# Constants on ScalarE's queue, a result stored in three pieces, and a next layer's slab that waits for returned rows

**Profiler page.** The page is one execution under the profiler, slowest core; times in us unless marked ns, Lnnn a source line. Parts: engine busy times, 40 slices in busy tenths (PEclk is TensorE's granted clock), DMA queues, the critical chain, the costliest instruction groups (busy, mean ns, idle before and its releaser), DMA issues.

```text
span 1735.3 us, 25338 instructions
## 1 busy us (share of the span) xinstructions
PE 1617.6 (93%) x10042; PEld 918.4 (53%) x10042; DVE 813.2 (47%) x1820; ACT 444.5 (26%) x1030; POOL 254.3 (15%) x334
## 2 busy tenths in 40 slices
PE   5999999999999989999879999999998997999987
PEld 2655655655555545544356565565555554545444
DVE  2455647677665630101245584657775553010104
ACT  2245513322310131111112662232332003111102
POOL 0010107527300000000001001442560000000000
PEclk8999999999999989999989999999999998999999
DMA  9353033161354729999922601412415662699993
GB/s 390 137 204 152 32 120 147 45 248 50 133 222 186 296 80 406 428 428 427 409 86 76 221 2 56 194 50 106 187 50 224 242 247 92 259 414 428 428 427 148
DMA packets 31583, 367.75 MB, mean 212 GB/s; under 512 B 4441, under 2 KB 5849, under 8 KB 8033
## 3 DMA queue, kind: packets, MB, share of 16 engines
q1 hardware_dynamic: 26592, 341.30, 48.3%
q0 software_dynamic: 3104, 12.13, 2.0%
q10 hardware_dynamic: 1760, 12.59, 1.8%
HBM read 358.72 MB, written 15.25 MB: 215 GB/s over the span
## 4 chain that ended last, share of the span: by engine, by line
PE 82%; DMA 8%; DVE 5%; issue 3%; ACT 2%; SPq 0%; DVEq 0%; ACTq 0%
PE bank L990 45%; PE bank L584 11%; PE bank L555 4%; DMA sb_slabs<-in_W 4%; PE bank L613 4%; PE bank L1117 3%; PE bank L1289 2%; DMA sb_arena<-in_W 2%; PE bank L1236 2%; PE bank L1219 1%; DMA sb_arena<-ybuf 1%; PE bank L1056 1%; PE bank L639 1%; PE bank L1369 1%; DVE sb_arena L449 1%
## 5 line engine op out<-in xcount | busy, mean ns | idle before, releaser
L990 PE MATMUL bank<-sb_arena,sb_slabs 128*128 128x384 f32 (+1 forms) x1960 | 663.1, 495 | 5.1 <-ACT sb_arena L1671 5.1
L990 PEld LDWEIGHTS bank<-sb_arena,sb_slabs 128*128 128x128 f32 x1960 | 369.2, 191 | 258.0 <-issue 21.2
L1753 DVE SCALAR_TENSOR_TENSOR sb_arena<-sb_slabs,sb_arena 128x1024 f32<-128x1024 f32 x136 | 166.5, 1224 | 43.5 <-DMA sb_arena<-cond_rows 19.5
L584 PE MATMUL bank<-sb_arena 128*64 128x512 f32 x512 | 115.8, 608 | 5.0 <-DMA sb_arena<-in_W 4.6
L2096 POOL DMA_INDIRECT ybuf<-sb_tmp,sb_idx x12 | 11.9, 992 | 720.7 <-ACT sb_arena L705 720.7
L584 PE MATMUL bank<-sb_slabs,sb_arena 128*64 128x512 f32 x512 | 112.4, 594 | 4.0 <-DMA sb_slabs<-in_W 4.0
L555 PEld LDWEIGHTS bank<-sb_arena 128*128 128x128 f32 x768 | 91.0, 199 | 18.1 <-issue 11.4
L555 PE MATMUL bank<-sb_arena 128*128 128x128 f32 x768 | 94.1, 285 | 6.4 <-DVE sb_arena L757 6.4
L1729 DVE RECIPROCAL sb_arena<-sb_arena 128x384 f32<-128x384 f32 x22 | 56.1, 2550 | 88.1 <-ACT sb_arena L1442 88.1
L444 POOL TENSOR_TENSOR sb_arena<-sb_arena 64x256 f32<-64x256 f32 x84 | 70.3, 837 | 184.9 <-ACT sb_arena L1611 97.8
L1629 ACT ACTIVATE sb_arena<-sb_arena 64x256 f32<-64x256 f32 x168 | 71.0, 423 | 77.8 <-DVE sb_arena L449 70.9
(11 more groups left out here) (231 smaller groups left out, 1789.3 us busy)
## 6 DMA issues: line engine op xcount, KB each, us to landing
sb_slabs<-in_W SPq DMA_DIRECT2D x108, 2048.0 KB, 12.9
sb_arena<-in_W SPq DMA_DIRECT2D x48, 2048.0 KB, 19.0
ybuf<-in_W POOLq DMA_DIRECT2D x6, 1024.0 KB, 8.5
sb_slabs<-in_W SPq DMA_DIRECT2D x6, 1024.0 KB, 8.7
sb_arena<-cond_rows ACTq DMA_DIRECT2D x6, 1024.0 KB, 9.4
sb_arena<-ybuf ACTq DMA_DIRECT2D x6, 1024.0 KB, 16.2
sb_slabs<-in_W SPq DMA_DIRECT2D x2, 1152.0 KB, 9.1
sb_xT<-in_xT SPq DMA_DIRECT2D x1, 1536.0 KB, 11.1
```

Of the source, the lines that this page charges most:

```text
L584: mm = nc.tensor.matmul(ps[half, :], lhsT=hg[:, k, half], rhs=w[i][:, k, :], start=(k == 0), stop=(k == KT - 1))
L990: mm = nc.tensor.matmul(out, lhsT=w, rhs=a, start=(i == 0), stop=(i == n - 1))
L1753: V.scalar_tensor_tensor(cond_scratch(stage), w[:, c, :], 1.0, cond_all(stage)[:, g * D:(g + 1) * D], ALU.mult, ALU.mult, accum_out=mod[:, ...
```

**Starting point.**

- median of 3 runs (lowest, highest): 1738.53 us (1737.92, 1739.11)
- profiled execution, its own time: 1737.24 us
- its span: 1735.3 us
- TensorE busy, mean granted clock: 93%, 0.971
- first constant issued, first slab issued (SyncE's queue): 0.74 us, 3.55 us
- moved in the 25 us 842 to 867 (end of first layer): 406 GB/s
- moved in the 25 us 1689 to 1714 (end of second layer): 242 GB/s
- moved from 770 to 832 us: 428 GB/s
- TensorE clock granted, 867 to 884 and 884 to 893 us: 0.80, 0.70
- the same, 1689 to 1723 us: 1.00
- norm's spreading matmuls, first layer's end, second's: 2.00 us, 1.12 us

**Computes.**

```python
for l in range(DEPTH):                          # DEPTH = 2
    h = rms_norm(x, n1) * (1 + sc1) + sh1       # sh, sc, g from silu(c) @ w_mod + b_mod
    x = x + g1 * mix(h)                         # attention, latent attention, gated recurrence
    h = rms_norm(x, n2) * (1 + sc2) + sh2
    x = x + g2 * hier_moe(h)                    # sum over top-2 experts of silu(h@eg) * (h@eu) @ ed
y = rms_norm(x, final_g)
```

**Patch.** The six constants are issued by ScalarE on its own queue, in another order. The result is stored in pieces of 3, 3 and 2 tiles of the 8 in place of 4 and 4. ScalarE signals `rows_in` after it has scaled the rows that came back, and SyncE waits for that signal before it issues the second layer's first slab (`qa`). A key used only on the first, counting pass of the program is renamed.

```diff
+Y_PIECES = (3, 6, 8)
...
@@ act_short(sc, l)
             turned(PAIRS - 1)
             rows_first()
+            nc.scalar.activation(rt[:, 397:398], eps[:, 0:1], ACT.Copy).then_inc(*signal("rows_in", l))
             rows_out(PAIRS - 1)
...
@@ act_general(sc, l)
+            nc.scalar.activation(rt[:, 397:398], eps[:, 0:1], ACT.Copy).then_inc(*signal("rows_in", l))
+            sc.wait_ge(*made("rows_in", l))
...
@@ block.scalar
+            for dst, src in ((cv[:, :], A["cv"]), (con[:, 0:CA], A["con"][:, 0:CA]), (cond_row, A["cr"]), (par[:, :, :], A["par"]),
+                             (lbl[:, :, :], A["lbl"]), (fing[:, :], A["fing"])):
+                sc.dma_start(dst, src).then_inc(dma_con, 16)
             sc.wait_ge(dma_con, 16 * NCDMA)
...
@@ block.sync
-            for dst, src in ((cv[:, :], A["cv"]), (con[:, 0:CA], A["con"][:, 0:CA]), (par[:, :, :], A["par"]), (lbl[:, :, :], A["lbl"]),
-                             (fing[:, :], A["fing"]), (cond_row, A["cr"])):
-                sp.dma_start(dst, src).then_inc(dma_con, 16)
...
+                if l and name == MIXER[0][0]:
+                    sp.wait_ge(*made("rows_in", l - 1))
...
-            for k in (KT // 2, KT):
+            done = 0
+            for k in Y_PIECES:
                 sp.wait_ge(*made("y_ready", k - 1))
-                sp.dma_start(A["y"][:, k - KT // 2:k, :], hT[:, k - KT // 2:k, :]).then_inc(dma_out, 16)
-            sp.wait_ge(dma_out, 16 * (5 * DEPTH + 2))
+                sp.dma_start(A["y"][:, done:k, :], hT[:, done:k, :]).then_inc(dma_out, 16)
+                done = k
+            sp.wait_ge(dma_out, 16 * (5 * DEPTH + len(Y_PIECES)))
```

More of the change, by code:

```diff
@@ L155, in of @@
     def of(self, name, key):
-        return self.known.get((name, key), ("dummy", 1)) if not self.known else self.known[name, key]
+        return self.known.get((name, key), ("eps", 1)) if not self.known else self.known[name, key]
 def program(nc, A, known):
```

**Outcome.** Run time stayed within half a per cent, up by 0.2%.

The changed kernel takes 1741.97 us (median of 19 runs) against 1738.36 us for the kernel before in the same comparison: ratio 1.002, 95% interval 1.0012 to 1.0028. It is slower by 2 to 5 us where 11 us less were forecast. One run of the kernel before read 5002.52 us; it doesn't move the median. The profiled execution has a span of 1738.6 us (before 1735.3).

What follows compares the result with a forecast made beforehand. Three waits, not TensorE, were taken to set the end: the returned-row load at the boundary, the second slab at the start, the last store. 8.3 + 2.2 + 0.8 = 11.3 us off 1738.5 gave 1727.3 us, 8 in 10 between 1723 and 1732.

Steps and rivals of the forecast that it cites:

- 7.7 less 0.2 plus 0.9: Layer boundary: 7.7 us from the shorter row-load-to-norm stretch, minus 0.2 for the added ScalarE instruction, plus about 0.9 for the clock.
- 12 us of waiting for late slabs: Boundary: TensorE waiting 12 us for held-back slabs would eat the whole sum and give about 1743 us; slower 0.02.
- The start: Kernel start: six constant issues taking 2.8 us leave the slabs' queue, their bytes still share the engines; 2.2 us gained.
- The boundary: Between the layers: holding two slabs back until the returned rows are in speeds the row load; 8.3 us gained.
- The extra 0.9 us for the clock: Boundary: the granted clock stays up for the norm, about 0.9 us more gained.
- The rival named: Boundary: held-back slabs arrive after TensorE wants them, against 11 us between likely landing and use; about 1743 us, slower 0.02.
- The store in three pieces: Kernel end: the last store has half its bytes, 0.39 MB or 0.9 us at 428 GB/s; 0.8 us of it counted.

**Why the prediction was wrong.**

The prediction was 1727.3 us with a range of 1723 to 1732, faster at 0.94; measured were 1741.97 us. Its sum was three terms: 8.3 us from holding the next layer's slabs back until the returned rows are in, 2.2 us from issuing the slabs earlier at the start, and 0.8 us from a smaller last store. Two of its figures don't add up: 7.7 less 0.2 plus 0.9 is 8.4 and not 8.3, and 12 us of waiting for late slabs would have given 1739 us (1727.3 + 12) and not 1743. Neither changes the outcome.

**The start, forecast as 2.2 us gained, cost 10.45 us. This is the main cause of the measured outcome.** The failing step reads "They leave the queue but their bytes still share the engines, so I count 2.2 us": of the 2.8 us that their issues had taken of the slabs' queue, 0.6 was taken off for their bytes (0.65 MB, 1.5 us at 428 GB/s), and a later arrival of the constants themselves was given no cost. Once they were on ScalarE's queue with 2 MB slabs issued on SyncE's queue in the same microseconds, they came through at the slabs' pace: a transfer of 336 KB and one of 4 KB each took 4 to 5.6 us, one with a single row per engine 1.1 us, and the last landed at 28.9 us instead of 5.5. ScalarE's first activation waits for all six and TensorE's first matmuls wait for it; they moved from 11.58 to 29.25 us, and the first-layer projection from 38.83 to 49.28. The order of the two queues' issues is what counts: before, all constants stood ahead of the first slab in one queue.

The two queues took turns, row by row. The move took ScalarE's queue from 1760 to 2512 packets in the page's count, 752 more, 47 for each of 16 engines: 41 rows and one more for each of the six transfers. All 752 went through between 2.8 and 28.1 us, and packet for packet with the slabs: while only the last constant was coming in (24.3 to 27.5 us), each of the two queues moved 81 packets, of 16 KB on the one and of at most 32 bytes on the other. A slab row of 16 KB at a sixteenth of 428 GB/s takes 0.61 us, so the 41 rows, each behind one slab row, make an estimate of 25.1 us; the stretch is 25.3 us long. The runs bear the reading out. With the constants put back on SyncE's queue the kernel took 1729.74 us (ratio 0.9947). With only the constants moved it took 1748.45 (ratio 1.0052). With the constants left on ScalarE's queue but SyncE waiting for their issue, 2.9 us, it took 1732.07 in a single run. With slab rows of half the size it took 1732.47, also a single run, and the last constant landed at 19.5 us. The 2.2 us themselves appear in none of the runs: in the one with half-size rows the first slab was issued as early as in the change and the last constant landed at 19.5 us, and the first-layer projection still started at 38.78 us (38.83 before).

The page of the Trainium skill titled DMA: Bandwidth & Descriptors says in its section on queues, rings and completion order that each transfer engine goes round-robin between the queues it has work for, at the granularity of packets, typically 9 to 17 descriptors. This case's trace agrees on the taking of turns. It doesn't show turns of 9 or more rows: the constant with one row per engine took 1.1 us where those with eight took 4.0 to 5.6, and in three successive microseconds the two queues moved 30 and 29, 23 and 23, 27 and 27 packets. Had this rule been weighed with row counts instead of bytes, the start would have been forecast as a loss.

**The boundary was right in kind, 7.05 us measured against 8.3.** The reading was that the second layer's end shows how the first one's goes without the next layer's slabs in the queue. From the last pair's up-projection matmuls to the norm's first summing matmul it is 34.33 us (852.54 to 886.87) where it was 41.78 (842.10 to 883.88), 7.45 gained against the 7.5 forecast (7.7 less 0.2). By the forecast's own first mark, the issue of the row load, it is 37.2 us (849.68 to 886.87) where it was 42.7, only 5.5 gained: the up-projection matmuls in between now waited 3.0 us for their slab, 1.0 before. The extra 0.9 us for the clock did not come: the granted clock held at 1.00 in 870 to 887 us (0.80 before, in 867 to 884), but fell to 0.76 in 887 to 896 us, where the norm's spreading matmuls took 1.99 us as before. A gap of 2.66 us in the summing matmuls, for which no release shows in the profile, was 2.14 before and absent at the second layer's end; its cause is open. Alone this part gives 1727.61 us, ratio 0.9932.

**The rival named, slabs held back that arrive too late, did not happen.** The first matmul that needs them waited 1.54 us, for VectorE (1.55 before).

**The store in three pieces**, forecast at 0.8 us, shows as 0.44 us from the first result tile to the end. It was not run alone; run-to-run differences of some microseconds would hide it.

Chances and range failed with the start term: no loss at the start was among the cases, although a wait for all six constants stood ahead of every matmul.

What stays open: the constants' move alone (+9.2 us by the medians) and the held-back slabs alone (-11.1) sum to -1.9 where the whole shows +3.6. With the constants moved, holding the slabs back is worth 5.6 us (+9.2 against +3.6). The traces of single runs differ by 2 to 3 us in stretches that no edit touches: from the first `qa` matmul to the last pair 803.3 us before and 805.3 with only the slabs held back, and from the second layer's `qa` to the end 842.4 and 839.5. From the first layer's `qa` to the second's it is 854.1 us before, 847.0 in the changed kernel (7.1 less), 850.0 with the constants back (4.0 less) and 849.3 with only the slabs held back (4.7 less). Whether the held-back slabs give more or less than the 6.8 to 7.05 us seen at the boundary is not settled.

**What to carry to other kernels.**

Moving small transfers to a second queue did not put them beside the large ones for free: they took turns with the large ones, and the delay was about the number of small rows per engine times the time of one large row, whatever the bytes. Count rows before you move such transfers. If everything waits for them, issue them ahead of the large stream, or make the stream wait for their issue. In the other direction the same sharing is worth using: a prefetch held back while a load on the chain ran, and used only 25 us after its issue, gave about 7 us at this boundary.

**What the runs showed of the hardware.**

- Two queues with work took turns packet for packet, whatever the size: 81 rows of 16 KB and 81 packets of at most 32 bytes in the same 3.2 us, 128 and 128 packets in 9 us where a 16 KB row took twice as long.
- A 4 KB transfer of 128 rows, issued last of six small ones, took 25 us to land beside a stream of slabs with rows of 16 KB, 15.8 us with slab rows of 8 KB, and 2.4 us where all were issued ahead of the stream on its queue.
- The same slabs cut into transfers of 64 partitions moved at 217 to 219 GB/s instead of 405 to 434, at a busy share of the engines of about 1.0 in both.
